# A two-layer decoder step with a mixture of experts: the final combination of experts' rows moved into the last job

**Profiler page.** How to read it: one execution, slowest core, us unless ns; L and a number is a source line. 1 busy time by engine, 2 the same in 40 slices (tenths; PEclk the granted TensorE clock), 3 DMA queues, 4 the chain that set the end, 5 groups by cost and what they waited for, 6 DMA issues and landing times.

```text
span 1772.8 us, 25806 instructions
## 1 busy us (share of the span) xinstructions
PE 1681.2 (95%) x10086; PEld 1390.8 (78%) x10086; DVE 1172.9 (66%) x1518; ACT 918.1 (52%) x1196; POOL 134.9 (8%) x182
## 2 busy tenths in 40 slices
PE   9999789999997899999999899999999999999994
PEld 7776478999995678998857687878888787878784
DVE  5653721776667544543344888989797979798883
ACT  3442522533427333333223677777777767686872
POOL 1103100000000023321011200000000000000001
PEclk9999879999998999999779999999999999999997
DMA  8832423543332220000024999899897979798982
GB/s 342 341 131 103 190 84 124 230 169 143 143 121 102 101 95 1 2 2 2 8 95 175 409 376 378 358 383 403 334 423 313 429 310 428 310 427 357 380 334 92
DMA packets 43797, 405.50 MB, mean 229 GB/s; under 512 B 5824, under 2 KB 8160, under 8 KB 14368
## 3 DMA queue, kind: packets, MB, share of 16 engines
q1 hardware_dynamic: 36880, 372.64, 52.2%
q0 software_dynamic: 6832, 31.66, 4.5%
HBM read 380.01 MB, written 26.30 MB: 229 GB/s over the span
## 4 chain that ended last, share of the span: by engine, by line
PE 88%; DVE 7%; ACT 2%; DMA 2%; issue 1%; POOL 0%; DVEq 0%; ACTq 0%; POOLq 0%
PE ps L2155 84%; DMA ring<-in_moe_w 1%; PE ps L2868 1%; DVE rest_ring L2005 1%; PE ps L2597 1%; PE ps L2545 1%; DVE arena L1588 0%; ACT arena L1118 0%; DVE arena L1462 0%; PE ps L2842 0%; DVE arena L1601 0%; DVE arena L1471 0%; DMA ring<-moe_back,moe 0%; DVE ring L1493 0%; PE ps L2912 0%
## 5 line engine op out<-in xcount | busy, mean ns | idle before, releaser
L2155 PE MATMUL ps<-head,hsel 128*128 128x512 f32 x1408 | 459.0, 397 | 6.4 <-DVE rest_ring L2005 6.4
L2005 DVE TENSOR_TENSOR rest_ring<-ring,head 128x2048 fp32r<-128x2048 f32 (+1 forms) x160 | 327.8, 2069 | 10.2 <-ACT head L1337 10.2
L2155 PEld LDWEIGHTS ps<-head,hsel 128*128 128x128 f32 x1408 | 265.2, 188 | 65.7 <-DVE rest_ring L2005 7.8
L2155 PE MATMUL ps<-arena,ring 128*128 128x288 f32 (+8 forms) x1536 | 278.8, 354 | 10.4 <-DVE arena L1804 6.6
L1337 ACT ACTIVATE head<-ring 128x2048 fp32r<-128x2048 f32 (+1 forms) x160 | 274.3, 1742 | 25.3 <-DMA ring<-in_moe_w 25.0
L2155 PEld LDWEIGHTS ps<-arena,ring 128*128 128x128 f32 (+4 forms) x1536 | 212.4, 202 | 73.8 <-issue 20.0
L2155 PE MATMUL ps<-rest_ring,hsel 128*128 128x512 f32 x576 | 225.3, 391 | 0.0
L2155 PE MATMUL ps<-head,actT_split 128*128 128x512 f32 x512 | 168.8, 393 | 8.1 <-issue 5.6
L2155 PE MATMUL ps<-rest_arena,head 128*128 128x288 f32 x704 | 174.7, 296 | 0.0
L2155 PE MATMUL ps<-rest_arena,rest_ring 128*128 128x288 f32 x528 | 155.5, 294 | 0.0
L2155 PE MATMUL ps<-h,ring 128*128 128x288 f32 (+2 forms) x624 | 133.8, 372 | 1.8 <-DVE h L1433 1.8
(11 more groups left out here) (341 smaller groups left out, 2428.8 us busy)
## 6 DMA issues: line engine op xcount, KB each, us to landing
ring<-in_moe_w SPq DMA_DIRECT2D x72, 2048.0 KB, 11.1
ring<-in_moe_w SPq DMA_DIRECT2D x72, 1024.0 KB, 7.7
arena<-in_moe_w SPq DMA_DIRECT2D x16, 2048.0 KB, 15.1
ring<-in_ffn_w SPq DMA_DIRECT2D x11, 2048.0 KB, 7.6
arena<-in_moe_w SPq DMA_DIRECT2D x16, 1024.0 KB, 12.9
ring<-in_ffn_w SPq DMA_DIRECT2D x11, 1024.0 KB, 5.0
moe_rows<-arena POOLq DMA_DIRECT2D x1, 6656.0 KB, 34.0
ring<-in_w_in SPq DMA_DIRECT2D x2, 3072.0 KB, 13.4
```

Source lines behind the costliest of these rows:

```text
L2005: V.tensor_tensor(mrest[s][:, o:o + w], mslot[s][:, o:o + w], mhead[c % 2][:, o:o + w].bitcast(F32), ALU.subtract).then_inc(sem("gu_split" ...
L2155: return nc.tensor.matmul(o, l, r, start=start, stop=stop, skip_group_check=skip)
```

**Timings so far.**

| | us |
| --- | --- |
| median of 3 runs | 1774.38 (1771.5 to 1775.12) |
| profiled execution, its own time | 1774.45 |
| its span | 1772.8 |
| TensorE busy | 1681.2 (95%) |
| VectorE busy | 1172.9 (66%) |
| ScalarE busy | 918.1 (52%) |
| GpSimd busy | 134.9 (8%) |

**Computes.**

```python
def _swiglu(h, wg, wu, wd):
    return (jax.nn.silu(h @ wg) * (h @ wu)) @ wd
...
def _moe(h, router, wg, wu, wd):
    f32 = jnp.float32
    logits = jnp.einsum('bld,de->ble', h.astype(f32), router.astype(f32))
    top_v, top_i = lax.top_k(logits, TOP_K)
    gates = jax.nn.softmax(top_v, axis=-1)
    combine = jnp.einsum('blk,blke->ble', gates, jax.nn.one_hot(top_i, N_EXPERTS, dtype=f32))
    y = jnp.zeros(h.shape, f32)
    for e in range(N_EXPERTS):
        y = y + combine[..., e:e + 1] * _swiglu(h, wg[e], wu[e], wd[e]).astype(f32)
    return y.astype(h.dtype)
...
            x = x + out
            x = x + _moe(_rms(x, W['norm_ffn'][layer]), W['moe_router'][io], W['moe_gate'][io],
                         W['moe_up'][io], W['moe_down'][io])
...
```

**Change tried.** The last job is now always the first block of expert 7 (index jl); extra blocks, if any, come before it. During that job the gathers, sums and adds for all other rows run, interleaved by chunk; the rows of expert 7's block are read as zeros there, since their part of moe_back is zeroed early. The last block's own rows don't go through DRAM: a 128 x 288 matrix of gates (sel_last) is built from the row numbers and turned by TensorE, and after the down products eight products of the block's result with this matrix give its part for all tokens, which VectorE adds to x. In the last chunk the down products are ordered by output half. x is stored in four parts of two column tiles. The buffers of the gathered rows lie elsewhere.

```diff
--- before.py
+++ after.py
@@ -338,9 +338,15 @@
         ohx, tmpx = [moe_area(64).rearrange("p (x i) -> p x i", x=4) for _ in range(2)]
         rk = moe_area(32)
         rsc = moe_area(3)
+        sel_last = moe_area(T)
         jobf = moe_area(8)
         jobi = moe_area(8).bitcast(I32)
-        pair = [[ring[:, (a_ * 3 + c) * D:(a_ * 3 + c + 1) * D] for c in range(3)] for a_ in range(2)]
+        spare = cst[:, CONST_COLS["m4"][0]:CONST_COLS["strict"][0]]
+        pair = [[htok[:, 0, :], spare[:, 0:D], htok[:, 0, :]], [xtok, ysb, xtok]]
+        gate_slot = spare[:, D:D + 3 * P].rearrange("p (c s) -> p c s", c=3)
+        slots_last = spare[:, D + 3 * P:D + 4 * P]
+        gate_last = [spare[:, D + 4 * P + 3 * i:D + 4 * P + 3 * i + 3] for i in range(2)]
+        DOWN_BANKS = [0, 1, 2, 7, 5, 6, 3, 4]
         moe_rows = nc.dram_tensor("moe_rows", ((NJ + 1) * P, D), F32, kind="Internal").ap()
         moe_back = nc.dram_tensor("moe_back", (NJ * P, D), F32, kind="Internal").ap()
 
@@ -804,19 +810,19 @@
             load_part(0, 0, 3, "gu")
             load_part(0, 0, 3, "dn")
             load_rest(0, 0, MS)
-            with sp.Fori(1, NE) as j:
+            with sp.Fori(1, NE - 1) as j:
                 load_rest(j, j, 0)
             sp.wait_ge(sem("jobs_ready"), 1)
-            njobs = sp.value_load(jobi[0:1, 4:5], min_val=NE, max_val=NJ)
-            with sp.If(njobs > NE):
-                with sp.Fori(NE, njobs) as j:
-                    e = sp.value_load(jobi[0:1, bass.ds(j - NE, 1)], min_val=0, max_val=NE - 1)
+            jl = sp.value_load(jobi[0:1, 4:5], min_val=NE - 1, max_val=NJ - 1)
+            with sp.If(jl > NE - 1):
+                with sp.Fori(NE - 1, jl) as j:
+                    e = sp.value_load(jobi[0:1, bass.ds(j - (NE - 1), 1)], min_val=0, max_val=NE - 1)
                     load_rest(j, e, 0)
-            yo = out["y"].rearrange("p (k t) -> p k t", t=T)
-            for c, (t0, n) in enumerate(TOK):
-                sp.wait_ge(sem("y_final"), 2 * c + 2)
-                sp.dma_start(yo[:, :, t0:t0 + n], x[:, :, t0:t0 + n]).then_inc(sem("y_stored"), 16)
-            sp.wait_ge(sem("y_stored"), 48)
+            load_rest(jl, NE - 1, 0)
+            for q in range(4):
+                sp.wait_ge(sem("y_final"), 6 + 2 * q + 2)
+                sp.dma_start(out["y"][:, 2 * q * T:(2 * q + 2) * T], xb[:, 2 * q * T:(2 * q + 2) * T]).then_inc(sem("y_stored"), 16)
+            sp.wait_ge(sem("y_stored"), 64)
 
 
         @block.gpsimd
@@ -852,8 +858,8 @@
                     pool.wait_ge(sem("pool_cleared"), 2)
                     pool.dma_start(moe_rows.rearrange("(b p) n -> p b n", p=P), zeros.unsqueeze(1).broadcast_to([P, NJ + 1, D]))\
                         .then_inc(sem("rows_zeroed"), 16)
-                    pool.dma_start(moe_back[NE * P:, :].rearrange("(b p) n -> p b n", p=P),
-                                   zeros.unsqueeze(1).broadcast_to([P, NJ - NE, D])).then_inc(sem("rows_zeroed"), 16)
+                    pool.dma_start(moe_back[(NE - 1) * P:, :].rearrange("(b p) n -> p b n", p=P),
+                                   zeros.unsqueeze(1).broadcast_to([P, NJ - NE + 1, D])).then_inc(sem("rows_zeroed"), 16)
                 nc.gpsimd.tensor_copy(convout[:, t, 0:3], pd[:, TP:TP + 3])
                 nc.gpsimd.tensor_copy(convout[:, t, 3:27].rearrange("p (b n) -> p b n", n=3), sp_[:, :, 4:7])\
                     .then_inc(sem("tail_saved"), 1)
@@ -944,7 +950,7 @@
             pool.wait_ge(sem("rows_scattered"), 96)
             pool.sem_inc(sem("ysb_free"), 1)
             pool.wait_ge(sem("jobs_ready"), 1)
-            njobs = pool.value_load(jobi[0:1, 4:5], min_val=NE, max_val=NJ)
+            jl = pool.value_load(jobi[0:1, 4:5], min_val=NE - 1, max_val=NJ - 1)
             def next_rows(j):
                 pool.wait_ge(sem("gather_full"), 2 * j + 2)
                 pool.dma_start(xtok, moe_rows[bass.ds(j * P + P, P), :]).then_inc(sem("xtok_loaded"), 16)
@@ -956,11 +962,15 @@
                 pool.sem_inc(sem("ysb_free"), 1)
 
             next_rows(0)
-            with pool.Fori(1, njobs) as j:
+            with pool.Fori(1, jl) as j:
                 next_rows(j)
                 store_rows(j)
-            store_rows(njobs)
+            pool.wait_ge(sem("gather_full"), 2 * jl + 2)
+            store_rows(jl)
             for c, (t0, n) in enumerate(TOK):
+                if c == 2:
+                    pool.wait_ge(sem("pair_summed"), 1)
+                    pool.wait_ge(sem("y_final"), 2)
                 for a_ in range(2):
                     pool.indirect_dma_start(pair[a_][c][0:n, :], None, moe_back,
                                             bass.IndirectOffsetOnAxis(ap=rows_in[0:n, 3 * a_ + c:3 * a_ + c + 1], axis=0))\
@@ -1371,7 +1381,13 @@
             A(gt[:, 1, :], gt[:, 0, :], ACT.Exp).then_inc(sem("gate_exp"), 1)
             load_functions(SILU)
 
-            def job(j, first):
+            def pair_scale(c):
+
+                n = TOK[c][1]
+                act.wait_ge(sem(f"pair_loaded{c}"), 32)
+                A(pair[0][c][0:n, :], pair[0][c][0:n, :], ACT.Copy, scale=gt[0:n, 2, c:c + 1]).then_inc(sem("pair_scaled"), 1)
+
+            def job(j, first, last=False):
                 if first:
                     for u in range(2):
                         token_heads(j, u)
@@ -1380,6 +1396,11 @@
                     rows_out(j)
                 heads(j, 1, "gu", range(2))
                 for c in range(FC + 1):
+                    if last and c == 4:
+                        act.wait_ge(sem("gather_full"), 2 * j + 3)
+                        A(sel_last, ps[:, 5, 0:T], ACT.Copy).then_inc(sem("hsel_head"), 1)
+                    if last and c in (3, 5, 7):
+                        pair_scale((c - 3) // 2)
                     if c < FC:
                         act.wait_ge(sem("gu_full"), FC * j + c + 1)
                         act.sem_inc(sem(f"gu_slot_free{c % MS}"), 1)
@@ -1397,18 +1418,20 @@
                         heads(j, c + 2, "gu", range(1, 2))
                     if c < FC - 1:
                         heads(j, c, "dn", range(1))
+                if last:
+                    act.wait_ge(sem("pair_summed"), 2)
+                    act.wait_ge(sem("gather_full"), 2 * j + 10)
+                    A(ysb[:, 0:512], ps[:, 3, :], ACT.Copy).then_inc(sem("y_out"), 1)
+                    return
                 for u in range(2):
                     token_heads(j + 1, u)
 
             job(0, True)
             act.wait_ge(sem("jobs_ready"), 1)
-            njobs = act.value_load(jobi[0:1, 4:5], min_val=NE, max_val=NJ)
-            with act.Fori(1, njobs) as j:
+            jl = act.value_load(jobi[0:1, 4:5], min_val=NE - 1, max_val=NJ - 1)
+            with act.Fori(1, jl) as j:
                 job(j, False)
-            rows_out(njobs)
-            for c, (t0, n) in enumerate(TOK):
-                act.wait_ge(sem(f"pair_loaded{c}"), 32)
-                A(pair[0][c][0:n, :], pair[0][c][0:n, :], ACT.Copy, scale=gt[0:n, 2, c:c + 1]).then_inc(sem("pair_scaled"), 1)
+            job(jl, False, last=True)
 
 
         @block.vector
@@ -2066,12 +2089,13 @@
             ins = V.tensor_scalar(flags[:, 8:16], rk[:, 24:32], 256.0, None, ALU.is_gt)
             V.tensor_scalar(q1, rv, 128.0, None, ALU.is_ge)
             V.tensor_scalar(q2, rv, 256.0, None, ALU.is_ge)
-            V.tensor_tensor(row, rv, e128, ALU.add)
             link(ins)
             link(V.tensor_tensor_scan(posn, C("ones")[:, 0:16], flags, 0.0, ALU.mult, ALU.add))
+            link(V.tensor_scalar(e128[:, :, NE - 1], posn[:, 15:16].broadcast_to([P, 3]), 128.0, 128.0 * (NE - 1), ALU.mult, ALU.add))
+            V.tensor_tensor(row, rv, e128, ALU.add)
             V.scalar_tensor_tensor(jrow[:, 0:8], posn[:, 0:8], 128.0, e128[:, 0, :], ALU.mult, ALU.subtract)
             link(V.tensor_tensor(jrow[:, 8:16], posn[:, 8:16], posn[:, 0:8], ALU.subtract))
-            link(V.tensor_scalar(jrow[:, 0:8], jrow[:, 0:8], 128.0 * (NE - 2), None, ALU.add))
+            link(V.tensor_scalar(jrow[:, 0:8], jrow[:, 0:8], 128.0 * (NE - 3), None, ALU.add))
             link(V.tensor_scalar(jrow[:, 8:16], jrow[:, 8:16], 128.0, -128.0, ALU.mult, ALU.add))
             V.tensor_tensor(q1, q1, jrow[:, 0:8].unsqueeze(1).broadcast_to([P, 3, NE]), ALU.mult)
             link(V.tensor_tensor(q2, q2, jrow[:, 8:16].unsqueeze(1).broadcast_to([P, 3, NE]), ALU.mult))
@@ -2089,7 +2113,7 @@
 
             V.tensor_copy(erow[:, 0:8], C("iota")[:, 0:NE])
             V.tensor_copy(erow[:, 8:16], C("iota")[:, 0:NE])
-            V.tensor_scalar(jobf[:, 4:5], posn[:, 15:16], float(NE), None, ALU.add)
+            V.tensor_scalar(jobf[:, 4:5], posn[:, 15:16], float(NE - 1), None, ALU.add)
 
             V.tensor_tensor(ohx, posn.unsqueeze(1).broadcast_to([P, 4, 16]),
                             C("iota")[:, 1:5].unsqueeze(2).broadcast_to([P, 4, 16]), ALU.is_equal).then_inc(sem("dve_link"), 1)
@@ -2099,7 +2123,35 @@
```

(129 more changed lines are left out.)

**After the run.** New time over old: 0.9965, so close to no change.

| | before | with the change |
| --- | --- | --- |
| median | 1772.92 us (1768.5 to 1782.5, 10 runs) | 1767.14 us (1762.7 to 1770.5, 10 runs) |
| ratio | | 0.9965, 95% interval 0.9951 to 0.9978 |
| profiled execution, its own time | 1774.45 us | 1762.72 us |
| its span | 1772.8 us | 1760.9 us |

The change makes the kernel faster by 5.8 us in the medians, where about 14 us had been forecast. The spans of the two profiled executions differ by 11.9 us, but that pair flatters the change: the first activation turn of the mixture (a turn is a transposition on TensorE) starts at 985.24 us before and at 980.03 us after, so 5.2 us of the 11.9 arose ahead of that turn, and another 1.5 us in the seven jobs ahead of the last. The changed kernel's profiled execution is also the fastest of its ten.

What follows compares the result with a forecast made beforehand. The prediction took gapless TensorE to bound the last job, followed by a 27.1 us serial tail. Sum: 1774.4 - 19.6 (tail) + 2.3 (transposes) + 3 (TensorE waits) = about 1760 us, range 1755 to 1766.

Steps and rivals of the forecast that it cites:

- What bounds the stretch: Last job and tail: TensorE gapless at full clock, busy 48.81 of 50 us, then a serial tail of 27.1 us.
- The new tail: Behind the last product: eight products 3.9 us, an add, the stretch to the end, handovers; 7.5 us, 19.6 us saved.
- The copy of the first output half: End of the last job: the first source half is copied while the last three products run.
- TensorE's added turns: Inside the last job: TensorE gets 27 more transposes and loses 8, about 2.3 us more.
- the removed turns of the next job's tokens: Inside the last job: the 8 transposes TensorE loses, taken off the added ones; eight took 1.04 us.
- Waits inside the job: Last job: TensorE waits charged at 3 us, with 0 to 8 possible.
- the gathers' bytes: Last job: gathers bring 2.4 MB, about 5.6 us at roughly 420 GB/s, onto full DMA engines.
- the way to a slowdown: Last job: late gathers make in-order ScalarE stop the product chain over 17 us, about 1780 us; chance of slower 0.03.
- VectorE's added work: Last job: three sums of 1.28 us and six adds, some 6 us, against 3.4 us free per 50.
- the rival cause: Last job, follow-up's rival: VectorE's added work limits; using the third group later shortens the job under 3 us.

**Why the forecast missed.**

The forecast was 1760 us, 14.4 us less than before, in a range of 1755 to 1766; the change gave 5.8 us (ratio 0.9965, interval 0.9951 to 0.9978) and 1767.1 us, above that range. **The cause of the outcome: the new tail gave 20.1 us, and the last job grew by 14.8 us, 8.7 of them because ScalarE, which works in order, stood 9.3 us before the gathers of the third token group, and 3.2 because VectorE built the gate columns where it was already behind. Of these 11.9 us some 3 are not the pauses themselves, but products behind them at a granted clock of 0.50.** With that group used two chunks later and nothing else changed, the kernel took 1755.7 us against 1770.8, ratio 0.991 (0.9892 to 0.9928); with all gathers taken out, 1757.7 us, ratio 0.992.

The last job is measured from the turns of its tokens to the end of its down products, and its periods from one turn of activations to the next, one for each chunk of weights.

Point by point:

- **What bounds the stretch: right.** Behind the last product the kernel before needed 27.1 us, a serial chain; ahead of it TensorE was busy for 48.81 of 50 us at the job's start, and gapless from 1700 us on.
- **The new tail, forecast at 7.5 us: right.** It is 7.0 us, with the eight products at two records each, as assumed (16 records, 4.04 us). The copy of the first output half did hide behind the last down products.
- **TensorE's added turns, forecast at 2.3 us: nearly right.** With every wait for a gather moved out of the way, the job was 3.2 us longer than before (3.4 by the start of the last down product); 2.6 of the 3.4 lie in the four stretches with added turns. The forecast took off the removed turns of the next job's tokens, but they returned nothing, since they had filled a wait: from the last activation turn to the start of the last down product it was 6.66 us before and after.
- **Waits inside the job, put at 3 us with 0 to 8 possible: the step that failed.** They are 11.6 us (14.8 less 3.2), from two sources. Some 3 of the 11.6 are a term that the sum did not have at all: behind both pauses the clock was granted at 0.50, and 12 products took 4.36 and 4.26 us instead of 2.81.
- **Source one, the third group, 8.7 us.** The forecast counted the gathers' bytes against the DMA engines, 5.6 us in all, and spread the delay. What counts is the time from one order to one arrival. The third group shares buffers with the first, so its gathers can be ordered only when the first group's second add has run, at 1703.40 us; ScalarE wants the rows at 1707.3 us. In the serial tail of the kernel before, the same pair was there 6.0 us after the order (0.87 us on GpSimd for the first, 0.30 us between them, 4.8 us for the second from issue to landing); at that pace it would have come 2.1 us late. In the job it took 13.2 us:

```profile
1703.40 4.34 POOL L975 DMA_INDIRECT arena<-moe_back,moe  x1 [32.34 <-DVE x L2151]
...
1708.05 2.21 POOL L975 DMA_INDIRECT moe<-moe_back,moe  x1 [0.30 <-issue]
...
1716.63 1.15 ACT L1388 ACTIVATE arena<-arena,moe 32x1024 f32<-32x1024 f32 x1 [9.33 <-DMA moe<-moe_back,moe]
```

  The first two lines of this timeline of the changed kernel are the gathers on GpSimd, 6.9 us to 1710.26 where the tail needed 2.0; then 6.4 us to the landing, where the tail needed 4.0. So 4.8 us were lost on GpSimd and 2.4 us in the queues. The third line is the wait. Behind it VectorE and then TensorE stand, because the next activation is ScalarE's next task: TensorE paused for 7.0 us, and the slower clock behind the pause added some 1.5 us. The forecast had named this course, but only as the way to a slowdown, at more than 17 us of waiting, and not at the 8.7 us that it cost.
- **Source two, the gate columns, 3.2 us.** The forecast spread VectorE's added work over the job's average slack and left out the small instructions that build the gate columns, from which the 128 x 288 matrix of gates is turned (1.6 us). Its "some 6 us" for the three sums and six adds is 7.2 us by the trace before (three sums of 1.28, four adds of 0.69 and two of 0.29 us). The gate columns stand where VectorE has no slack. The timeline of VectorE at the job's start, before and then after:

```profile
1656.57 6.68 DVE L2005 TENSOR_TENSOR rest_ring<-ring,head 128x2048 fp32r<-128x2048 f32 x3
1663.18 0.41 DVE L2111 TENSOR_TENSOR moe<-moe,ps 128x256 f32<-128x256 f32 x1
1663.51 2.28 DVE L1999 TENSOR_TENSOR rest_ring<-ring,head 128x2048 fp32r<-128x2048 f32 x1
```
```profile
1656.53 0.41 DVE L2163 TENSOR_TENSOR moe<-moe,ps 128x256 f32<-128x256 f32 x1
1656.86 0.42 DVE L2128 TENSOR_TENSOR_SCAN cst<-cst 128x128 f32<-128x128 f32 x1
1657.19 0.21 DVE L2130 TENSOR_TENSOR cst<-moe 128x3 f32<-128x3 f32 x2
1657.43 0.22 DVE L2132 TENSOR_TENSOR cst<-cst 128x3 f32<-128x3 f32 x1
1657.69 0.88 DVE L2134 TENSOR_SCALAR cst<-cst,moe 128x128 f32<-128x128 f32 x3
1658.50 2.27 DVE L2022 TENSOR_TENSOR rest_ring<-ring,head 128x2048 fp32r<-128x2048 f32 x1
```

  No line has idle time before it: VectorE is still working off the splits of the first chunks. The next split starts 1.97 us after the start of the activation product (the 128x256 instruction) instead of 0.33, so everything behind it comes 1.6 us later, and TensorE's pause before the second period's down products grew from 0.78 to 2.43 us. The other 1.5 us of the 3.2 are the slower clock behind that pause. The second period grew from 9.46 to 12.64 us; it was 11.04 us with the third group alone used later, where the clock stayed at 1.00, 12.52 us without any gather, where it was granted at 0.50 again, and 9.50 and 9.49 us in two runs with the gate columns a chunk later. So the columns' own cost is 1.6 us, and the clock doubled it in two of three runs.
- **VectorE's sums and adds, the rival cause: a small cost at most.** With all three groups and the gate columns used later VectorE did all of this work, and the whole job was 3.4 us over before by the start of the last down product, 2.6 of them in the stretches with added turns. What is left for everything else is 0.8 us.

Moving one wait uncovers the next: with the third group two chunks later, the gate columns one chunk later and the first group's use left where it was, the fourth period rose to 13.1 us, ScalarE standing 5.1 us before the first group's gathers, and the kernel took 1759.7 us (ratio 0.994, 0.9921 to 0.9958). With all three groups and the gate columns later it took 1756.6 us against 1773.1 (ratio 0.9911, 0.9894 to 0.9927), its job 105.4 us.

**What to carry to other kernels.**

When work is moved from an idle tail into a loaded stage, take its times from the stage where it will run. A gather held GpSimd for 0.9 us in the tail and for up to 5.1 us in the job. Latency grows as well: here a store of 512 KB landed in 2.9 us in the tail and in 10.3 us (median) during the jobs, which the trace before already showed. An engine that works in order turns one late arrival into a stall of everything behind it, so place the use by the order and the latency, and where a reused buffer delays the order, put the use later. Price added work by the backlog of the chunk it is put into, not by the job's average slack. And look at the granted clock behind a pause: here two pauses of 2.4 and 7.0 us cost another 1.5 us each.

**What the runs showed of the hardware.**

- **VectorE's subtractions hold up GpSimd's gathers.** One gather takes 0.85 to 1.00 us of GpSimd with VectorE idle, and 1.83 to 2.31 us beside subtractions (tensor_tensor) with both inputs in SBUF, with the DMA engines otherwise empty; the landing, 5.3 and 5.5 us, does not move. The Trainium skill, "SBUF — State Buffer", section "Who interferes with whom", says that a VectorE instruction with two SBUF inputs contends with a GpSimd instruction that reads SBUF, and the runs agree as far as a gather, which takes its row numbers from SBUF, is one. The same section infers that a tensor_tensor does not hold up the writing of DMA descriptors; for these gathers the time on GpSimd doubled beside it, and the measurement decides. In the loaded job three of the six took 4.3 to 5.1 us; the subtractions alone gave 2.31 us at most, and what adds the rest stays open.
- **Small transfers land later in a stage whose DMA engines are full.** In 50 us with a DMA share of 1.01 and 424 GB/s, 512 KB stored from GpSimd landed after 10.4 us, and in the idle tail after 2.9, though GpSimd's part was 0.54 us both times. No run changed the load of the DMA engines alone, so this is a difference between two stages.
- **TensorE's clock in the tail.** In the old tail, behind 15 us in which TensorE had nothing to do, the clock was granted at 0.50 (the lower level, 1.2 GHz) and eight turns took 1.94 us; in the new one, with no such pause ahead of it, it stays at 1.00 (2.4 GHz) to the end, and eight such turns within the job take 1.04 us.
- **And inside the job, behind much shorter pauses.** The clock was granted at 0.50 behind pauses of TensorE of 7.00, 2.43, 2.35 and 2.27 us, and the 12 products that followed took 4.26 to 4.42 us; in one run it stayed at 1.00 behind a pause of 2.35 us, and they took 2.85 us, as the 2.81 us behind 0.78 us in the kernel before. Why two pauses of the same length differ stays open.
